# A two-block transformer kernel: memory planes split inside the recurrence's last tile, norm scales applied at evictions, group norm sums placed between memory key units

### What is the reference?

```python
y = rwkv7_scan(rh, wh, kh, vh, kk, ah)                 # recurrence over 512 tokens, 8 heads of 64
mean = jnp.mean(y, -1, keepdims=True)                  # group norm over the 64 columns of a head
var = jnp.mean(jnp.square(y - mean), -1, keepdims=True)
y = ((y - mean) * lax.rsqrt(var + GN_EPS)).reshape(B, S, RWKV_WIDTH)
y = y * lnx_w + lnx_b + bonus
y_rwkv = y * g
h = h + jnp.concatenate([y_rwkv, y_diff], axis=-1) @ w_out
# memory cross attention
hn, memn = rms_norm(h, norm_mem_w), rms_norm(mem, norm_src_w)
q, k, v = hn @ w_mq, memn @ w_mk, memn @ w_mv          # 4 heads of 256
pr = jax.nn.softmax(q k^T * 256 ** -0.5)
h = h + (pr v) @ w_mo
# second block, first layer: sparse attention A and gated linear attention B
lg = log_sigmoid(g_low @ w_gate_up + b_gate) / 16      # b = cumsum(lg) in chunks
ob = rmsnorm(ob, g_gla) * silu(og)
h = h + jnp.concatenate([oa, ob], axis=-1) @ w_out_ab
```

### What was edited?

- The memory (256 tokens) is loaded while the last tile of the recurrence runs, and its 8 planes are rounded, squared and split between the steps of that tile on ScalarE and VectorE. They are multiplied by the weight of the norm only; the factor 1/rms (RSS) is applied where memory keys and values are evicted, now by VectorE.
- Group norm sums stand between the memory key units. The planes of `out` are split in the order 4 to 7, 0 to 3.
- h is rounded and split as each `out` unit is added (`split_residual`), without 1/rms; that factor is applied where the queries are evicted, now by VectorE.
- B's gate sums are made in place, without the copy, and between the index steps. Unit 29, B's norm and gating are moved into the softmax steps of A.
- Unused `end_stage` helpers are dropped, and planes are laid out anew.

```diff
@@ scalar
             for t in range(TT):
+                if t == 3:
+                    act.wait_ge(sems["bq_mm"], 4)
+                    act.dma_start(MT, mem_d).then_inc(sems["mem_in"], 16)
                 level_ev(t, 0)
+                if t == 3:
+                    act.wait_ge(sems["mem_in"], 16)
+                    act.wait_ge(sems["ch_in"], 8)
+                    source(0, 1)       # round and square two planes; 2,3 / 4,5 / 6,7 after later steps
 ...
+            act.wait_ge(sems["norm_ms"], N_SRC + 1)
+            f(LNS, PB[0][:, 0:MEM], ACT.Ln, scale=1.0 / 1024, bias=sc("eps1")).then_inc(*A.inc())
+            act.wait_ge(*A.latest)
+            f(RSS, LNS, ACT.Exp, scale=-0.5).then_inc(*A.inc("norm_rs"))
             y_evict(TT - 1)
-            act.dma_start(MT, mem_d).then_inc(sems["mem_in"], 16)
 ...
-            for k in range(KT):
-                f(SQ[:, k, 0:MEM], MT[:, k, :], ACT.Square).then_inc(*A.inc("norm_sq"))
-            rstd(N_SRC, "eps1", MEM)
-            round_x("src", N_SRC)
-            act.wait_ge(sems["mix_out"], 4)
-            round_x("out")
+            for k in range(4, KT):
+                round_plane("out", k)
+            for k in range(4):
+                act.wait_ge(sems["mix_out"], k + 1)
+                round_plane("out", k)
 ...
+            split_residual(N_MEM, "mem", lambda k: vec("norm_mem", k, k + 1), RL, ACC)
+            rstd(N_MEM, "eps1")
@@ vector
+            def mem_key(m):
+                dve.wait_ge(sems["w_used"], UNIT["mem_k"] + m + 1)
+                dve.wait_ge(sems["norm_rs"], RS_DONE[N_SRC])
+                tt(MK[:, m, :], PB[m % 4][:, 0:MEM], RSS, ALU.mult).then_inc(*D.inc("mk_ev"))
+            def mem_query(m):
+                dve.wait_ge(sems["norm_rs"], RS_DONE[N_MEM])
+                dve.wait_ge(sems["w_used"], UNIT["mem_q"] + m + 1)
+                stt(MQ[:, m, :], PB[6 + m % 2][:, :], 1.0 / 16, RS, ALU.mult, ALU.mult).then_inc(*D.inc("mq_ev"))
-            for k in range(KT):
-                add_squares(N_SRC, k, MEM)
-            dve.wait_ge(sems["mem_in"], 16)
-            scale_out(N_SRC, lambda k: MT[:, k, :], "norm_src", MEM, x="src")
 ...
-            residual(N_MEM, "out", lambda k: k % 4)
-            scale_out(N_MEM, lambda k: H[:, k, :], "norm_mem", x="mem")
+            split_residual(N_MEM, "out", lambda k: k % 4, "mem", lambda k: vec("norm_mem", k, k + 1), RL, ACC)
+            for m in range(8):
+                mem_value(m)
 ...
-            for p in range(2):
-                dve.tensor_tensor_scan(GE[0][:, p, :], cst("reset128"), GB[:, p, :], 0.0, ALU.mult, ALU.add)
-            dve.tensor_copy(GB, GE[0]).then_inc(*D.inc("gb_ready"))
-            rel(1, GE[1])
-            rel(2, GE[0])
+            # in the index steps: n == 3, 9: scan of GB[:, p] in place; n == 15, 21: rel(1), rel(2)
 ...
-            evict(29)
-            for h in range(4): stt(HN[:, 4 + h, :], PB[4 + h], vec("g_gla"), GSQ[:, h, :], ...)
-            for h in range(4): tt(HN[:, 4 + h, :], HN[:, 4 + h, :], OG[:, h, :], ALU.mult)
+            # in the softmax steps of A: i == 1: gla_norm(0..3); i == 2: evict(29), gla_gate(0..2); i == 3: gla_gate(3)
@@ tensor
+            mem_key(0)
+            mem_key(1)
+            for p in range(4):
+                group_sum(p, HN[:, p, :], (sems["y_ev"], 8), "gn_c")
+            mem_key(2)
+            for p in range(4):
+                group_sum(p, SIG[:, p, :], (sems["gn_sq"], p + 1), "gn_ln")
+            for m in range(3, 8):
+                mem_key(m)
-            project(8, 0, "ev_act", "src", width=MEM, evbase=evb)
-            project(8, 0, "norm_h", "out", evbase=RES[N_MEM])
+            project(8, 0, "norm_h", "out", first="unit", evbase=RES[N_MEM])
 ...
-            project(2, 6, "ev_act", "mem", evbase=evb + 16, banks=8)
+            project(2, 6, "mq_ev", "mem", first="unit", banks=8)
 ...
-            for i in range(30):
+            for i in range(29):
 ...
+                if i == 1:            # second softmax step of A
+                    project(1, 3, "ev_dve", "ab", first=False, evbase=EVD[29] - 1, banks=8)
```

More of the change, by code:

```diff
@@ L289, in sub @@
             return AR[64 * half:64 * half + 64, plane, 64 * n:64 * n + 64]
-        mview = AR[:, 0:8, :].rearrange("p a (b m) -> p (a b) m", m=MEM)
-        MT, MN = mview[:, 0:8, :], mview[:, 8:16, :]
-        MK = AR[:, 8:12, :].rearrange("p a (b m) -> p (a b) m", m=MEM)
+        MT = AR[:, 27:31, :].rearrange("p a (b m) -> p (a b) m", m=MEM)
+        MK = AR[:, 4:8, :].rearrange("p a (b m) -> p (a b) m", m=MEM)
+        SQS = [AR[:, a, MEM * b:MEM * b + MEM] for a in (0, 1, 61, 62) for b in range(2)]
+        ACCS, LNS, RSS = AR[:, 4, 0:MEM], AR[:, 5, 0:MEM], AR[:, 2, 0:MEM]
         MV = AR[:, 19:23, :].rearrange("p (t a) n -> p t (a n)", t=2)
-        MNH = arr(40, 44).rearrange("p a (b m) -> p (a b) m", m=MEM)
-        MNL = arr(4, 8).rearrange("p a (b m) -> p (a b) m", m=MEM)
+        MNH = arr(23, 27).rearrange("p a (b m) -> p (a b) m", m=MEM)
+        MNL = [arr(a, a + 1)[:, 0, MEM * b:MEM * b + MEM] for a in (11, 12, 13, 3) for b in range(2)]
         MQ, MO = AR[:, 48:56, :], AR[:, 40:48, :]
         MPR, MPT = AR[:, 32:34, :], AR[:, 34:36, :]
-        SPLITS = {"mix": [53, 54, 55, 56, 57, 59, 60, 58], "src": None, "out": range(24, 32), "mem": range(24, 32),
-                  "mo": range(0, 8), "mlp0": range(48, 56), "ab": [34, 56, 57, 58, 59, 60, 61, 62],
+        SPLITS = {"mix": [53, 54, 55, 56, 57, 59, 60, 58], "src": None, "out": range(40, 48), "mem": [15, 16, 17, 18, 27, 28, 29, 30],
+                  "mo": [23, 24, 25, 26, 37, 38, 39, 2], "mlp0": range(48, 56), "ab": [34, 56, 57, 58, 59, 60, 61, 62],
                   "oab": range(18, 26), "mlp1": range(40, 48), "c": range(48, 56), "oc": range(8, 16),
                   "mlp2": range(40, 48)}
-        ORDER = {"oab": (4, 5, 6, 7, 0, 1, 2, 3)}
+        ORDER = {"oab": (4, 5, 6, 7, 0, 1, 2, 3), "out": (4, 5, 6, 7, 0, 1, 2, 3)}
+        MEM_LOW = (0, 1, 8, 9, 10, 14, 31, 36)
         def k_order(x):
@@ L588, in _ @@
                     tokens_ev(t + 1, 0, 7)
+                else:
+                    source(2, 3)
                 level_ev(t, 2)
@@ L591, in _ @@
                     y_evict(t - 1)
+                if t == 3:
+                    source(4, 5)
                 level_ev(t, 3)
+                if t == 3:
+                    source(6, 7)
                 if t < 3:
@@ L616, in _ @@
                 f(SIG[:, p, :], SIG[:, p, :], ACT.Exp, scale=-0.5).then_inc(*A.inc("gn_rs"))
-            act.preload_act_table_set("natural_log")
-            act.wait_ge(sems["mem_in"], 16)
-            for k in range(KT):
-                f(SQ[:, k, 0:MEM], MT[:, k, :], ACT.Square).then_inc(*A.inc("norm_sq"))
-            rstd(N_SRC, "eps1", MEM)
-            round_x("src", N_SRC)
-            act.wait_ge(sems["mix_out"], 4)
-            round_x("out")
-            for m in range(8):
-                used("mem_k", m)
-                f(MK[:, m, :], PB[m % 4][:, 0:MEM], ACT.Copy).then_inc(*A.inc("ev_act"))
-            act.preload_act_table_set("natural_log")
-            for k in range(KT):
[L632 to L649, removed]
+            act.wait_ge(sems["on_out"], 4)
+            for k in range(4, KT):
[3 more added lines that the diff above has]
+                round_plane("out", k)
+            act.preload_act_table_set("natural_log")
+            act.preload_act_table_set("natural_log")
+            split_residual(N_MEM, "mem", lambda k: vec("norm_mem", k, k + 1), RL, ACC)
+            rstd(N_MEM, "eps1")
+            for m in range(8):
+                act.wait_ge(sems["vt_tr"], VT["mem"] + m + 1)
+                f(MV[:, :, tile(m)], PB[5 + m % 2][:, 0:MEM].rearrange("p (t n) -> p t n", t=2), ACT.Copy).then_inc(*A.inc("ev_act"))
             steps = STEPS["mem"]
@@ L803, in _ @@
                     tr_evac("A", i - 2, steps[i - 2][1] + 1, 2)
+                if i == 2:
+                    gate(29)
+                if i == 3 or i == 4:
+                    for h in (2 * i - 6, 2 * i - 5):
+                        act.wait_ge(sems["gla_out"], h + 1)
+                        round_plane("oab", 4 + h)
                 if i >= PIPE:
@@ L937, in scale_out @@
                         rest(x, k)
[L939 to L946, removed]
             def rd(out, in_, op, negate=False):
@@ L1134, in correction, with source @@
                     .then_inc(*D.inc("lv_xev"))
+            def source(*ks):
+                for k in ks:
+                    dve.wait_ge(sems["x_hi"], SPLIT_NO["src"] * KT + k + 1)
+                    stt(x_lo("src", k), MT[:, k, :], vec("norm_src", k, k + 1), x_hi("src", k).bitcast(F32), ALU.mult, ALU.subtract)\
+                        .then_inc(*D.inc("x_lo"))
+                    dve.wait_ge(sems["norm_sq"], N_SRC * KT + k + 1)
+                    if k:
+                        dve.wait_ge(*D.latest)
```

(131 more changed lines are left out.)

54 lines of the change are left out of this document (23 added, 31 removed).

### What did one profiled run look like?

The page is one execution under the profiler, slowest core; times in us unless marked ns, Lnnn a source line. Parts: engine busy times, 40 slices in busy tenths (PEclk is TensorE's granted clock), DMA queues, the critical chain, the costliest instruction groups (busy, mean ns, idle before and its releaser), DMA issues.

```text
span 2324.8 us, 31723 instructions
## 1 busy us (share of the span) xinstructions
PE 2150.7 (93%) x13158; PEld 1735.9 (75%) x13158; DVE 1033.8 (44%) x1445; ACT 599.3 (26%) x1203; POOL 1191.9 (51%) x660
## 2 busy tenths in 40 slices
PE   6998785978999999997987899999999989999999
PEld 4775674767888888874766688888877767888887
DVE  6886545233542022465996553013235565320220
ACT  2234434122321012112333422012125562210210
POOL 4661002663466666652333166666655335666665
PEclk9999998999999999998999999999999999999999
DMA  5321001332223333321111033333332212333332
GB/s 189 91 75 35 3 4 46 93 98 64 64 91 100 94 96 100 94 87 45 55 55 54 22 97 95 95 100 97 94 90 65 63 46 73 96 95 100 97 93 90
DMA packets 49658, 182.58 MB, mean 79 GB/s; under 512 B 5504, under 2 KB 5632, under 8 KB 49280
## 3 DMA queue, kind: packets, MB, share of 16 engines
q1 hardware_dynamic: 49248, 179.10, 25.3%
q10 hardware_dynamic: 288, 1.77, 0.2%
HBM read 178.75 MB, written 2.10 MB: 78 GB/s over the span
## 4 chain that ended last, share of the span: by engine, by line
PE 81%; DVE 11%; ACT 4%; issue 2%; POOL 1%; DMA 0%; SPq 0%; ACTq 0%; DVEq 0%; POOLq 0%
PE PB L1584 22%; PE PB L1585 22%; PE PB L1587 22%; PE PB L1548 10%; DVE AR L906 5%; ACT AR L423 3%; PE PB L1551 2%; PE PB L1566 1%; PE PB L1641 1%; DVE AR L909 1%; DVE HN L909 1%; POOL WL L407 1%; DVE AR L913 1%; DVE SM L1350 1%; DVE AR L1353 1%
## 5 line engine op out<-in xcount | busy, mean ns | idle before, releaser
L1585 PE MATMUL PB<-AR_r,WL 128*128 128x512 f32 (+1 forms) x2496 | 962.9, 387 | 0.0
L405 POOL TENSOR_SCALAR WH<-W 128x1024 fp32r<-128x1024 f32 x328 | 356.0, 1085 | 1094.9 <-PE PB L1587 778.3
L407 POOL TENSOR_TENSOR WL<-W,WH 128x1024 fp32r<-128x1024 f32 x328 | 836.1, 2549 | 27.4
L1587 PE MATMUL PB<-AR_r,WH 128*128 128x512 f32 (+1 forms) x2496 | 606.5, 385 | 0.0
L1585 PEld LDWEIGHTS PB<-AR_r,WL 128*128 128x128 f32 x2496 | 474.3, 190 | 97.1 <-issue 4.8
L1587 PEld LDWEIGHTS PB<-AR_r,WH 128*128 128x128 f32 x2496 | 464.0, 189 | 92.9
L1584 PE MATMUL PB<-HN_r,WH 128*128 128x512 f32 x1256 | 504.8, 402 | 0.6 <-POOL WL L407 0.6
L1584 PE MATMUL PB<-AR_r,WH 128*128 128x512 f32 (+1 forms) x1240 | 471.7, 383 | 13.0 <-ACT AR L423 8.2
L423 ACT ACTIVATE AR<-AR 128x512 f32<-128x512 f32 (+4 forms) x278 | 160.3, 616 | 761.0 <-DVE AR L909 673.6
L1548 PE MATMUL PB<-AR 64*64 64x64 f32 (+5 forms) x4736 | 256.0, 250 | 53.9 <-ACT AR L423 25.9
L906 DVE TENSOR_TENSOR H<-H,PB 128x512 f32<-128x512 f32 x80 | 55.0, 688 | 521.0 <-PE PB L1587 485.6
(11 more groups left out here) (102 smaller groups left out, 1052.7 us busy)
## 6 DMA issues: line engine op xcount, KB each, us to landing
W<-weights_in SPq DMA_DIRECT2D x328, 512.0 KB, 3.6
C<-constants_in SPq DMA_DIRECT2D x1, 2784.0 KB, 16.3
H<-x_in SPq DMA_DIRECT2D x4, 512.0 KB, 6.5
h_out<-H SPq DMA_DIRECT2D x8, 256.0 KB, 4.5
AR<-mem_in ACTq DMA_DIRECT2D x1, 1024.0 KB, 4.8
V<-vectors_in ACTq DMA_DIRECT2D x1, 703.0 KB, 4.4
C<-constants_in SPq DMA_DIRECT2D x1, 68.0 KB, 3.4
```

Source lines behind the costliest of these rows:

```text
L405: pool.tensor_scalar(WH[:, u % 2, :], w, 1.0, 1.0, ALU.mult, ALU.mult).then_inc(sems["w_round"], 1)
L407: pool.tensor_tensor(WL[:, u % 2, :], w, WH[:, u % 2, :].bitcast(F32), ALU.subtract)\
L1585: pe.matmul(out, ll, rh, start=False, stop=False)
L1587: ins = pe.matmul(out, lhs(k)[0], rhs(k)[0], start=False, stop=stop and k == KT - 1)
```

### How fast was the old version?

| | us |
|---|---|
| median of 3 runs | 2325.42 |
| the profiled execution, and its span | 2326.58, 2324.8 |
| TensorE (PE) busy | 2150.7 (93%) |
| GpSimd (POOL) busy | 1191.9 (51%) |
| VectorE (DVE) busy | 1033.8 (44%) |
| ScalarE (ACT) busy | 599.3 (26%) |
| POOL per weight unit, mean of L405 and of L407 | 1.085 and 2.549 |
| PE busy in 360 to 380, 380 to 400, 400 to 420 us | 8.52, 14.75, 10.88 of 20 |
| granted clock in the same three | 0.77, 0.72, 0.74 |
| granted clock in 480 to 500 and 500 to 520 us | 0.74, 1.00 |
| PE busy in 600 to 900 us | 299.87 of 300 |
| longest wait of PE in the index steps, at 1061.60 us | 6.89 |

### What was predicted before the run?

PE was taken to bound the kernel, waiting in two places the change touches. Gains of 28 + 14 + 6 + 3 = 51 us gave 2274 us; the prediction was 2275 us, range 2262 to 2292.

### Did it help?

New time over old: 0.9878, so faster.

| | before | after |
|---|---|---|
| median | 2328.35 us (4 runs, 2324.76 to 2332.22) | 2299.13 us (4 runs, 2297.3 to 2301.06) |
| ratio, 95% interval | | 0.9878 (0.986 to 0.9896) |
| span of the profiled execution | 2324.8 us | 2296.9 us |

The median before is now that of the three runs above and a fourth. The kernel became 27.9 us faster by the spans; 50 had been forecast. A time of 2299 lies outside the stated range of 2262 to 2292. To see where the time went, take the moment at which the same work starts in both traces. All times are in us.

What follows compares the result with a forecast made beforehand.

Steps and rivals of the forecast that it cites:

- the 28 us forecast: Recurrence handover to `out`: earlier memory split and interleaved group norm start `out` at 398 instead of 426, gain 28 us net.
- 6 + 3 in the second block: Second block: 6 us from norm and gating moved into softmax steps, 3 us from the index steps' shorter wait.
- way to slower: Tile 3's serial steps stretch some 30 us, VectorE's evictions beside softmax cost 25: 2335 us; chance of slower 0.02.
- 4 us of loss to the last tile of the recurrence: Tile 3 loses about 4 us to 31 more small operations on ScalarE and VectorE, within the 28 us net.
- The key units were to come every 3.6 us: Memory key units before `out`: those after the first two are paced by POOL's 3.6 us a unit.
- nothing holds the values but POOL: End of `out` to first query unit: one ready unit and seven of 3.6, 28 us instead of 42.3; gain 14 us.
- the one of 6.89: Second block's index steps: this wait of 6.89 us shrinks; with VectorE busy afterwards, 3 us is counted.
- Moving the last unit, the norm and the gating into the softmax steps: Second block, unit 29's eviction to softmax's first low part: half of 12.6 us counted, 6 us; unit 29's work fills idle time.

### Why was the prediction right in direction and wrong in size?

**The main cause of the gain was named rightly.** The changed kernel takes 2299.13 us instead of 2328.35, and by the spans as much as its whole gain of 27.9 us is there when the `out` projection starts: 398.00 us instead of 426.02, the 28 us forecast. Behind that point losses and gains cancel. The largest part that a run shows is the early split of the memory planes: with them split behind the recurrence again, and nothing else undone, `out` starts at 410.46 and the kernel takes 2311.08 us. So 12.5 us of the 28 are that split, which puts TensorE on the first key unit at 361.62 with no wait. With the group norm's sums ahead of the key units again the kernel takes 2304.97 us; from the memory's norm sum to the start of `out` it needs 44.96 us instead of 41.23, but to the first query unit 129.59 instead of 129.35. So their placement is worth 3.7 us at `out` and 0.2 by the queries. The two were undone separately; the other 11.8 us (no scaling ahead of the split and keys no longer evicted by a waiting ScalarE are candidates) were not isolated.

**Where the other 23 us went.** The prediction's sum was 28 us up to `out`, 14 in the value units, 6 + 3 in the second block, 51 in all. Measured were 28.0, 4.3 and 7.0, with two losses that it had put at nothing: 5.8 us in the eight `out` units and 5.5 in the memory attention. (Its way to slower set 55 us of losses against the 51; that gives 2329 us, not the 2335 it states.)

**That the 28 came out exactly is partly luck.** The prediction gave 4 us of loss to the last tile of the recurrence for 31 small operations; it lost some 2 (its last matmuls end at 361.69, and at 359.82 with the split behind it). The key units were to come every 3.6 us and came every 4.23. The group norm's chain was taken to end about when the key units do, at 398; `out` started then, but its last high parts came at about 402 and low parts later.

**A failed step: the operands of the first `out` unit were taken to be ready in time.** The prediction put the eight `out` units at no change. The group norm's chain ended too late for the first: TensorE waited 2.04 us ahead of it and 1.97 in it, and ran most of it at the low clock (mean 0.57 over the unit, 1.00 before). So that unit took 11.9 us and all eight 49.97 instead of 44.13: 5.8 us lost, some 2 of them waiting and the rest clock. With the group norm's sums ahead of all key units the same unit had shorter waits, kept the full clock and took 8.8 us. The chain was late at least in part because VectorE and POOL hold each other up: its eight operations took 16.86 us against 11.16 before, as POOL was splitting without a pause, and POOL's units came every 4.23 us instead of 3.50. Leaving four operations out of the chain brought the queries only 2.0 us forward, as those behind them became slower (8.09 us for four instead of 5.04).

**The failed step that cost most: "nothing holds the values but POOL", 14 us, brought 4.3.** From the end of `out` to the first query unit the kernel takes 38.15 us, not 28. The matmul that sums h's squares still stood behind the first value unit in TensorE's queue, and waited 6.00 us for VectorE's additions, of 2.8 us each beside POOL; behind it POOL had no buffer to fill, and TensorE came back at the low clock (the sum's two matmuls took 2.04 us). Putting that one matmul behind the second value unit made the stretch from the start of `out` to the first query unit 6.3 us shorter (81.84 us instead of 88.12; the two matmuls took 1.10). The prediction had looked at which data are needed and not at what else stands in the queue.

**The memory attention was put at no change and lost 5.5 us.** The query evictions moved from ScalarE to VectorE, behind a softmax scale that takes 2.35 us beside a split. TensorE's waits for the queries grew from 4.2 us to 8.6. With the evictions ahead of the scale the stretch took 86.34 us instead of 92.0, as before the change (86.47), though the span did not gain by it (2298.8 us). The prediction named this only in its way to slower.

**In the second block 9 us were forecast and 7.0 came, divided otherwise.** Sums of the gates between the index steps: 3 us forecast, 5.7 measured; PE's waits there fell by 5.2 us (13.3 to 8.1, the one of 6.89 is gone) and the clock rose from 0.83 to 0.88. Where variants of the changed kernel had the old clock of 0.83, the same steps took 58.8 to 59.2 us against 61.92 before, a gain of about 3; so the rest of the 5.7 came with the clock. Moving the last unit, the norm and the gating into the softmax steps: 6 forecast, 1.4 measured from the end of the index steps to `out_ab`. From the unit 28 products on, 1253.48 to 1314.21 before and 1226.67 to 1286.27 after, the waits fell by 3.7 us (19.8 to 16.1), and the clock fell from 0.89 to 0.83. This part was read from the two traces only; no run undid it.

**No term allowed for the clock.** The granted clock is at one of two levels, 1.2 or 2.4 GHz, and in a stretch with many short waits its mean lay between, at 0.88 or lower in the index steps. Repairing the value stretch alone won 6.3 us there and none at the end (span 2297.1 against 2296.9), for later stretches with the same waits ran at 0.95 instead of 0.98 and at 0.83 instead of 0.88. That repair and the queries ahead of the scale together won 10.8 us by the first `mem_o` unit and 7.8 us at the end (2290.87 us). Whether a repair lowers the clock further on, or the clock differs by chance from one execution to the next, these runs do not settle.

### What carries over to other kernels?

Where one engine prepares operands for the stream without a pause, price every SBUF-to-SBUF operation of its neighbour at the pace of that engine's instructions (here 2.1 us instead of 0.74), and both as slower; the work that read PSUM was free of it here (0.69 us). When a computation is moved out of the way, look also at what waits in the same queue: a sum of one matmul, standing one unit too early, cost 6 us here. And judge a local repair by its stretch and by the end: in stretches full of short waits a difference in the clock alone was worth 2.5 to 4.6 us here, as much as a repair brings. The start of a trace can be 3 us off as well, so measure from a mark ahead of the edit.

### What did the runs show of the hardware?

- VectorE beside POOL: a 128x512 operation between SBUF planes took 2.1 us on average and 0.74 us while POOL stood still; with an operand in PSUM it took 0.69 us; a 128x256 scale 2.35 us instead of 0.35; POOL's unit 4.23 us instead of 3.50.
- The granted clock of the index steps was 0.88, 0.83 or 0.78 in the profiles of the changed kernel and its six variants, with PE's waits there equal (8.1 us); the stretch took 56.3, 58.8 to 59.2, and 60.87 us with them. The Trainium skill (TensorE: Matmul & The Clock Gate, "Part 1: The HAM clock gate") says that the gate is set by how busy the engine has been recently. No run here shows why the same steps, with the same waits, ran at three different mean clocks.
